# Regrouping the first head's preparation in a gated-delta-rule block: copy order, one small scale, one semaphore, and the placement of filler products

## What was changed

The semaphore `lev_ready` goes, and in `parts` the copies to `lev32` come after those to `inv`; `base_turned(0)` now waits for all of `parts(0)` instead of the DMA alone. The small product `vgain` moves on VectorE from behind the 31 inversion steps to ahead of them, with its wait on `k_root`, which GpSimd signals when its power operation on `krs` (L1201) is done. Four `z_silu` instead of five lie inside the steps, at other places, and the later `z_tanh` and `z_silu` shift in their lists. On TensorE the 24 products (unit z7) ahead of `level_32a(0)` go, and the fills behind it become 10, 10, 8 and 10 instead of four times 6; `fill_to(48)`, which stood without work, now issues the 10 that are left.

```diff
@@ ScalarE
-            for h in range(H - 3):
+            for h in range(H - 2):
                 z_tanh(h)
...
+                for b in range(NBLK):
+                    act.activation(blocks_of(inv, b), blocks_of(low, b, g), ACT.Copy)
                 for b in range(2):
                     r, c = slice((2 * b + 1) * BLK, (2 * b + 2) * BLK), slice(2 * b * BLK, (2 * b + 1) * BLK)
-                    act.activation(lev32[r, :, c], lo[r, :, c], ACT.Copy).then_inc(s["lev_ready"], 1)
-                for b in range(NBLK):
-                    act.activation(blocks_of(inv, b), blocks_of(low, b, g), ACT.Copy)
+                    act.activation(lev32[r, :, c], lo[r, :, c], ACT.Copy)
...
             decay_t(0)
-            z_tanh(H - 3)
-            z_tanh(H - 2)
             parts(0)
             turned_32(0)
+            z_tanh(H - 2)
             inv_32(0)
@@ VectorE
             silu2("v0", vT[:, :])
+            dve.wait_ge(s["k_root"], 1)
+            dve.scalar_tensor_tensor(out=vgain[:, :, :], in0=krs[:, :, :], scalar=0.5, in1=gates[:, :, 0, :],
+                                     op0=ALU.mult, op1=ALU.mult).then_inc(s["v_gain"], 1)
...
             for j in range(BLK - 1):
-                if j in (2, 10, 16, 21, 27):
-                    z_silu((2, 10, 16, 21, 27).index(j))
+                if j in (2, 12, 18, 25):
+                    z_silu((2, 12, 18, 25).index(j))
...
-                dve.wait_ge(s["parts_ready"], g + 1) if g else dve.wait_ge(s["inv_in0"], 16 * NBLK)
+                dve.wait_ge(s["parts_ready"], g + 1)
...
             decay_min(0)
-            dve.wait_ge(s["k_root"], 1)
-            dve.scalar_tensor_tensor(out=vgain[:, :, :], in0=krs[:, :, :], scalar=0.5, in1=gates[:, :, 0, :],
-                                     op0=ALU.mult, op1=ALU.mult).then_inc(s["v_gain"], 1)
-            for h in range(5, H - 1):
+            for h in range(4, H - 2):
                 z_silu(h)
             base_turned(0)
             inv_t_32(0)
+            z_silu(H - 2)
             k_sides(0)
@@ TensorE
-                pe.wait_ge(s["lev_ready"], g * 2 + 2)
...
-            fill(24)
             level_32a(0)
-            fill(6)
+            fill(10)
             level_32b(0)
             k_rows(0)
-            fill(6)
+            fill(10)
             level_64a(0)
-            fill(6)
+            fill(8)
             level_64b(0)
-            fill(6)
+            fill(10)
             w_product(0)
             qk_products(0)
```

More of the change, by code:

```diff
@@ L345, in build @@
             zeroed clamped dexp k_sq kk_ps ss_ps k_norm low_ready low_out k_root v_gain
-            lb_in lb_ps inv_step inv_out inv_in0 inv_in1 parts_ready lev_ready base_ready
+            lb_in lb_ps inv_step inv_out inv_in0 inv_in1 parts_ready base_ready
             l32_ps l32_ev l32_r l32_inv l32_t l64_ps l64_ev l64_r l64_t kn_ps kside w_ps w_ev qk_ps attn_ready
```

## The computation

```python
# chunk_gated_delta_rule: 8 heads, head width 128, chunks of 64
lower = where(strict, einsum(k_beta, k) * decay, 0)
sol   = triangular_solve(lower + eye, [v * beta, k_beta * exp(gc)], unit_diagonal=True)
u, w  = split(sol)
attn  = einsum(q, k) * decay
for each chunk:                      # a scan over the state
    v_new = u - w @ state
    o     = q_dec @ state + attn @ v_new
    state = state * g_last + k_dec.T @ v_new
# then o * rsqrt(mean(o*o)) * norm_w * silu(z), and @ w_out
...
```

## The kernel as it stood

| what | value |
|---|---|
| median of 3 executions (lowest, highest) | 1174.62 us (1174.47, 1176.6) |
| profiled execution: own time, span in the trace | 1176.6 us, 1174.8 us |
| TensorE matmul busy | 1119.1 us, 95% of the span |
| VectorE, ScalarE, GpSimd busy | 50%, 40%, 41% |
| mean granted clock of TensorE | 0.979 |
| granted clock in the slice from 147 to 176 us, in tenths | 8 (the slices around it: 9) |
| one unit of 24 products, z2 to z4, from `z_tanh` to `z_tanh` | 5.44 us (starts 121.76, 127.20, 132.64) |
| TensorE idle between 112 and 162 us | none |
| TensorE idle before the first `v_new` product, at 163.19 us | 0.79 us, ended by `vbeta` of VectorE |

### Its profile

How to read it: one execution, slowest core, us unless ns; L and a number is a source line. 1 busy time by engine, 2 the same in 40 slices (tenths; PEclk the granted TensorE clock), 3 DMA queues, 4 the chain that set the end, 5 groups by cost and what they waited for, 6 DMA issues and landing times. The chain is left out here.

```text
span 1174.8 us, 16417 instructions
## 1 busy us (share of the span) xinstructions
PE 1119.1 (95%) x5820; PEld 908.8 (77%) x5820; DVE 587.1 (50%) x1246; ACT 469.8 (40%) x1002; POOL 486.7 (41%) x280
## 2 busy tenths in 40 slices
PE   5999989999999899999999999899999999999995
PEld 3888878888887787888888888777788888656674
DVE  3597735566646564532122126445663554344465
ACT  5544335555534432432232234343333434343343
POOL 4576411232226495575475475455121211123220
PEclk8999989999999899999999999899999999999998
DMA  7443432111112452552542543512112010001011
GB/s 218 119 120 97 129 93 58 46 53 56 36 37 81 143 161 68 166 160 74 178 143 75 175 144 99 147 40 70 53 37 64 5 60 27 10 9 37 19 37 72
DMA packets 161175, 100.36 MB, mean 85 GB/s; under 512 B 24065, under 2 KB 154445, under 8 KB 160077
## 3 DMA queue, kind: packets, MB, share of 16 engines
q1 hardware_dynamic: 160812, 98.80, 29.0%
q10 hardware_dynamic: 288, 0.59, 0.2%
HBM read 96.21 MB, written 3.16 MB: 85 GB/s over the span
## 5 line engine op out<-in xcount | busy, mean ns | idle before, releaser
L1161 POOL TENSOR_TENSOR wlo<-stage,whi 128x1024 fp32r<-128x1024 f32 (+1 forms) x105 | 272.5, 2600 | 254.8 <-ACT whi L705 254.6
L2092 PE MATMUL ps<-hhi,whi 128*128 128x512 f32 (+1 forms) x744 | 307.9, 414 | 8.4 <-DVE hlo L1747 2.4
L2092 PE MATMUL ps<-hlo,whi 128*128 128x512 f32 (+1 forms) x744 | 303.7, 408 | 0.0
L2092 PE MATMUL ps<-hhi,wlo 128*128 128x512 f32 (+1 forms) x744 | 296.8, 399 | 0.0
L2092 PEld LDWEIGHTS ps<-hhi,whi 128*128 128x128 f32 (+1 forms) x744 | 141.9, 191 | 50.8 <-issue 17.0
L2092 PEld LDWEIGHTS ps<-hhi,wlo 128*128 128x128 f32 (+1 forms) x744 | 142.0, 191 | 25.6
L705 ACT ACTIVATE whi<-stage 128x1024 fp32r<-128x1024 f32 x104 | 109.5, 1055 | 130.5 <-PE ps L2092 99.8
L2092 PEld LDWEIGHTS ps<-hlo,whi 128*128 128x128 f32 (+1 forms) x744 | 142.5, 192 | 24.7 <-issue 3.1
L1250 POOL TENSOR_TENSOR wlo<-stage,whi 128x1024 fp32r<-128x1024 f32 (+3 forms) x40 | 73.4, 1838 | 197.7 <-ACT whi L991 197.7
L2092 PE MATMUL ps<-ahi,whi 128*128 128x512 f32 x320 | 127.6, 399 | 4.9 <-POOL alo L1238 3.2
L1067 ACT ACTIVATE prob<-ps,aneg 128x128 f32<-128x128 f32 (+1 forms) x96 | 50.6, 527 | 201.4 <-issue 103.7
(11 more groups left out here) (365 smaller groups left out, 1800.0 us busy)
## 6 DMA issues: line engine op xcount, KB each, us to landing
stage<-dn_w_in SPq DMA_DIRECT2D x32, 512.0 KB, 4.0
stage<-mlp_w_up SPq DMA_DIRECT2D x32, 512.0 KB, 4.6
stage<-mlp_w_down SPq DMA_DIRECT2D x32, 512.0 KB, 4.5
mod_w<-ada_w SPq DMA_DIRECT2D x8, 1536.0 KB, 6.4
stage<-w_in SPq DMA_DIRECT2D x17, 512.0 KB, 3.6
gcrow<-gc_rows SPq DMA_DIRECT2D x16, 256.0 KB, 3.5
stage<-dn_w_out SPq DMA_DIRECT2D x8, 512.0 KB, 3.6
stage<-w_in SPq DMA_DIRECT2D x9, 256.0 KB, 2.9
```

Of the source, the lines that this page charges most:

```text
L1161: pool.tensor_tensor(wlo[:, slot, 0:ks, 0:cols], stage[:, slot, 0:ks, 0:cols], whi[:, slot, 0:ks, 0:cols], ALU.subtract).then_inc(s["w_lo" ...
L2092: mm = pe.matmul(bank, w[:, slot, k - ks[0], 0:width], x[:, k], start=(i == 0), stop=(i == len(todo) - 1))
```

## Forecast, written ahead of the run

TensorE was taken to bound this stretch: about 7.8 us of new idle, less 1.6 covered, leaves +6.2; less 1.5 for the clock gives +4.7 us, so 1179.3 us, range 1175.8 to 1183.5.

## Measured

Run time went up by 0.84%.

| what | before | after |
|---|---|---|
| median of 4 executions (lowest, highest) | 1174.55 us (1174.05, 1176.6) | 1184.28 us (1183.2, 1186.09) |
| profiled execution: own time, span | 1176.6, 1174.8 us | 1184.73, 1182.8 us |
| TensorE matmul busy | 1119.1 us | 1120.5 us |
| mean granted clock | 0.979 | 0.982 |

The ratio is 1.0084, 95% interval 1.0072 to 1.0096: the kernel became 9.7 us slower, about twice the forecast 4.7 us and outside the range. TensorE has the same work and, over the whole span, nearly the same clock; most of the time went into idle, as the span is 8.0 us longer and TensorE's busy time only 1.4 us.

The account below looks back on a forecast made before the run.

Parts of the forecast that it names:

- the inversion starts later behind the power operation: VectorE, ahead of the inversion steps: start about 3.3 us later, 0.6 given back by one z_silu less in the steps.
- the copies, 2.35 us, now stand ahead of the transposes: Before the first join: transposes that began ahead of any copy now wait for all copies, 145.09 to 147.44 us.
- the length of the chain to the first join: Inversion to first join: transposes end near 146.0 + 2.7 + 2.4 = 151.1 us; the join starts there instead of 148.77.
- The round trip of the inverse blocks by DMA: Between inversion and transposes: hidden under the z units before; not among the two things said to lengthen the chain.
- 7.8 us of new idle: TensorE, in z units and ahead of the first join: could arrive at 143.3 us, so about 7.8 us become idle.
- What the moved products cover: Ahead of first v_new and second join: the 24 products cover an estimated 1.6 us of 0.79 and 2.07 idle.
- the drop of TensorE's granted clock behind the second join: After the two old idles: 0.50 for about 6.5 us, some 3 us of work, may vanish; half counted, -1.5 us.

## Looking back

### Why the prediction was too small

The kernel went from 1174.55 to 1184.28 us, forecast 1179.3 us with a range up to 1183.5 us. The main cause has two parts of about equal size. First, the small product `vgain`, put ahead of the inversion steps together with its wait for GpSimd, delays the whole inversion by 5.4 us: moved alone into the kernel before it gave 1180.43 us (ratio 1.0048), and taken back out of the change it gave 1179.66 us (1.0040 instead of 1.0084). Second, the first transposes wait for all of ScalarE's copies while the products of unit z7 no longer stand ahead of the join that needs them: with the copy order and the wait put back the change took 1179.84 us (1.0041), and with both parts put back 1175.53 us (1.0005, interval 0.9996 to 1.0015).

- **The direction and the two causes were named.** The prediction said that the inversion starts later behind the power operation and that the copies, 2.35 us, now stand ahead of the transposes. Both hold: VectorE waited 5.35 us for the power operation, and the copies took 2.33 us.
- **The step that failed is the length of the chain to the first join.** The prediction had the transposes end near 151.1 us, 5.1 us later than before: 2.7 us for the later start of the inversion and 2.4 us of copies. With 1.07 us added to the times after, as the first 108 us of that trace ran so much shorter, they ended at 155.2 us, 9.2 us later. Most of the missing 4.1 us lies in two terms.
  - *`vgain` was taken as 0.18 us, its duration before, and took 2.34 us.* At its new place GpSimd's weight split (114.33 us, 2.35 us long) starts as the power operation ends. With the split made to wait for `vgain`, `vgain` took 0.19 us and the steps started 2.0 us sooner. The Trainium skill, "SBUF — State Buffer", section "Who interferes with whom", says that a VectorE instruction with two SBUF inputs contends with a GpSimd instruction that reads SBUF, that the port pair they share is an exclusive lock, and that issue order decides who blocks. The trace agrees: `vgain` reads `krs` and `gates`, both in SBUF, started behind the split (114.39 against 114.33 us) and ended with it, at 116.73 us, the split at 116.68 us.
  - *The round trip of the inverse blocks by DMA was taken as unchanged.* From the end of the last inversion step to the read back, 5.5 us passed instead of 2.7. The write left 1.6 us late: it stands behind a weight load in the queue's list (143.16 us), which was issued as GpSimd's split of the slice ended (143.13 us), and the split waited for ScalarE's work on z4. The read then followed the write after 3.9 us instead of 2.7. Of these 2.8 us, 1.3 were hidden, since before the change ScalarE was still busy when the blocks came back and began the copies 4.3 us after the read went out, now 3.0. The later inversion is not the main reason: with `vgain` moved alone into the kernel before, the write left 0.02 us after the last step, and with `vgain` put back in the change it was still 1.1 us late. So it goes mainly with the moved `z_silu`: with `vgain` put back, ScalarE's work on z4 began at 134.00 us, right after a `z_silu` at its new place. No run took this term out by itself; with both parts of the main cause put back it was there too (1.1 us late) and the time was as before.
  - The rest is small: before, the transposes had begun 0.33 us ahead of the first copy (144.76 against 145.09 us), which the 2.4 us left out.
- **The idle was therefore under-sized.** The forecast was 7.8 us of new idle; the trace has 9.2 us (5.5 us in the z units, the products that run under the inversion, and 3.7 us ahead of the first join). It is 1.4 us more than forecast and not 4.1, in part because TensorE itself came later to the join: a granted clock of 0.72 from 126 to 132 us is some 1.7 us of work. What the moved products cover was sized well: 1.6 us forecast, 2.86 - 1.05 = 1.8 us measured.
- **The clock gave nothing back.** The prediction counted 1.5 us for the drop of TensorE's granted clock behind the second join. That drop, 0.50 from 168 to 174 us, went, but the idle at 124 to 126 us and that ahead of the first join were each followed by a drop, 0.53 and 0.57, and the lost clock, summed over windows of six microseconds, is 3.4 us before and after. With `vgain` put back, 3.59 us of idle stayed ahead of the join and the clock stood at 0.50 for five microseconds; with both parts put back the idle there is 1.19 us and the clock stays at 1.00, behind the second join too.
- **The parts do not add up singly.** The copy order and wait alone, in the kernel before, gave 1175.51 us (1.0007, not to be told from none): there the 24 filler products of unit z7 run while the copies do, and TensorE shows no wait. The moved products, z_tanh and z_silu alone gave 1175.53 us (1.0005). The wait and the moved products together, with `vgain` in its old place, gave 1179.66 us (1.0040). So the wait costs only where nothing covers it, and the moved products cost only where the chain is long.
- **What stays open.** Of the 9.7 us the two traces show 8.1 up to the second head. The profiled execution of before (1176.6 us) was the longest of its kernel, and about 1 us of it lies in the first 30 us, where its granted clock was 0.83 against 1.00. With both parts put back, the trace is 1.6 us shorter than before up to the second head, as the drop of the clock behind the second join is gone, while the time shows no gain; where this was lost is not known. How the 4.6 to 5.5 us that `vgain` costs divide between its wait and the shared port is only bounded: freeing the port alone took 0.8 us off the median, not clear of the noise, since the longer drop of the clock at the first join took the rest.

### What to carry to other kernels

Before a small operation with a wait is moved to the head of a long dependent chain, look at when its producer really ends and at what runs beside it there: here a 0.18 us product cost the chain 5.4 us. A move of filler work and an added wait can each be free and still cost 4.7 us together, so filler should be taken away from a wait only after the chain behind it has been re-timed. An idle gap of TensorE is to be priced with the half clock that followed it in the trace, not by its length alone.

### What the runs showed of the hardware

Unexpected was how a chain that was freed by 2 us, with GpSimd's split held back until `vgain` was done, could return only 0.8 us: with the first join at 152.21 instead of 154.16 us, the drop of the granted clock (0.50 until 158 us) covered more of the work behind it, and the next group of products began 6.12 instead of 4.90 us later. The idle gaps of 3.6 to 3.9 us ahead of the first join were each followed by about half clock; those of 1.2 and 1.3 us at the same place were not. But the length of a gap alone does not tell: the same wait of 3.03 us ahead of z2 was followed by 1.00 from 118 to 124 us in the change and by 0.50 with the copy order put back.

Beside GpSimd's split the four `dec` products, which also read two operands in SBUF, took 1.73 to 2.19 us in the five runs where they met one; in the other three they took 1.13 us. The same write of the first head's inverse blocks landed 3.8 to 3.9 us after its issue in the five runs where a weight load had gone out 0.4 us ahead of it, and 2.2 to 2.6 us where the load had gone out 1.4 to 1.9 us ahead.
